# Unit 1 of the input projection in three rounded passes, the squares of x added in a tree, the bias rows made inside unit 0

## What was changed

Three things are changed. Unit 1 is split as the later units are, and its product runs as three passes over the whole unit (hi*hi, then hi*lo, then lo*hi), each pass waiting for its own operands. The squares of x are made as the pieces of x arrive and are added in pairs, in four additions, in place of one reduction over all eight chunks. The bias rows are made between chunks 3 and 4 of unit 0. The transposes of the norm's factors move from before to after unit 2's product, and VectorE makes the low parts of units 1 and 2 ahead of the reciprocal of the norm.

```diff
-UNSPLIT = 2
+UNSPLIT = 1
@@ ScalarE
-            for c in range(0, KD, 2):
-                act.activation(x_sq[:, c, :], x_raw[:, c, :], ACT.Square).then_inc(squared, 1)
+                if c != 4:
+                    for cc in (4, 6) if c == 6 else (c,):
+                        act.activation(x_sq[:, cc, :], x_raw[:, cc, :], ACT.Square).then_inc(squared[0], 1)
...
+            hi(1)
             act.wait_ge(sumsq_done, 1)
             act.wait_ge(eps_ready, 1)
             act.activation(row256[:, :], bank(4)[:, 0:T], ACT.Sqrt, bias=stat(0), scale=1.0 / D).then_inc(rms_sqrt, 1)
-            for u in range(UNSPLIT, 10):
+            for u in range(2, 10):
                 hi(u)
@@ TensorE
             for k in range(KD):
+                if k == 4:
+                    pe.wait_ge(s_relb, 32)
+                    for h in range(HEADS):
...
+                    last.then_inc(bias_mm, 1)
...
             pe.wait_ge(squares_added, 1)
             mm(bank(4)[:, 0:T], ones[:, :], x_ss, True, True).then_inc(sumsq_done, 1)
-            pe.wait_ge(s_relb, 32)
-            for h in range(HEADS):
...
-            last.then_inc(bias_mm, 1)
-            landed(pe, 1)
-            for j in range(2):
-                for k in range(KD):
-                    last = mm(bank(1)[:, j * T:(j + 1) * T], ring[:, 1, k * BLOCK + j * P:k * BLOCK + (j + 1) * P],
-                              h_t[:, k, :], k == 0, k == KD - 1)
+            for i, (w, x) in enumerate(((hi_of(1), h_hi), (hi_of(1), h_lo), (lo_of(1), h_hi))):
+                if i == 0:
+                    pe.wait_ge(h_hi_ready, 1)
+                    pe.wait_ge(hi_ready, 1)
+                elif i == 1:
+                    pe.wait_ge(h_lo_ready, 1)
+                else:
+                    wait_lo(pe, 1)
                 for k in range(KD):
+                    for j in range(2):
+                        last = mm(bank(1)[:, j * T:(j + 1) * T], w[:, k * BLOCK + j * P:k * BLOCK + (j + 1) * P],
+                                  x[:, k, :], i == 0 and k == 0 and j == 0, i == 2 and k == KD - 1,
+                                  skip_group_check=True)
             last.then_inc(unit_used, 1)
-            pe.wait_ge(row_ready, 1)
-            for b in range(TB):
-                last = pe.transpose(bank(4)[:, b * P:(b + 1) * P], row256[:, b * P:(b + 1) * P], ident[:, :])
-            last.then_inc(row_turned, 1)
...
                 columns_unit(u, b)
+                if u == 2:
+                    pe.wait_ge(row_ready, 1)
+                    for t in range(TB):
+                        last = pe.transpose(bank(4)[:, t * P:(t + 1) * P], row256[:, t * P:(t + 1) * P], ident[:, :])
+                    last.then_inc(row_turned, 1)
@@ VectorE
-            for c in range(1, KD, 2):
+            def pair(first, n):
+                chain(tt(x_sq[:, first:first + n, :], x_sq[:, first:first + n, :], x_sq[:, first + n:first + 2 * n, :],
+                         ALU.add))
+            for i, c in enumerate(range(1, KD, 2)):
                 dve.wait_ge(s_xt[x_piece[c]], 16)
                 ts(h_t[:, c, :], x_raw[:, c, :], consts[:, C_MIX + c:C_MIX + c + 1], None,
                    ALU.mult).then_inc(h_ready[1], 1)
-            for c in range(1, KD, 2):
-                tt(x_sq[:, c, :], x_raw[:, c, :], x_raw[:, c, :], ALU.mult).then_inc(squared, 1)
-            dve.wait_ge(squared, KD)
-            dve.tensor_reduce(x_ss, x_sq.rearrange("p c t -> p t c"), AX, ALU.add).then_inc(squares_added, 1)
+                if c == 5:
+                    continue
+                for cc in (5, 7) if c == 7 else (c,):
+                    tt(x_sq[:, cc, :], x_raw[:, cc, :], x_raw[:, cc, :], ALU.mult).then_inc(squared[1], 1)
+                if c == 3:
...
+                    pair(0, 2)
...
+            pair(4, 2)
+            chain(tt(x_sq[:, 0:2, :], x_sq[:, 0:2, :], x_sq[:, 4:6, :], ALU.add))
+            tt(x_ss, x_sq[:, 0, :], x_sq[:, 1, :], ALU.add).then_inc(squares_added, 1)
...
+            lo(1)
+            lo(2)
             dve.wait_ge(rms_sqrt, 1)
             dve.reciprocal(row256[:, :], row256[:, :]).then_inc(row_ready, 1)
-            lo(2)
...
```

More of the change, by code:

```diff
@@ L214, in block_kernel @@
         dve_chain, dve_tail_chain, pool_chain = sem("dve_chain"), sem("dve_tail_chain"), sem("pool_chain")
-        squared, squares_added = sem("squared"), sem("squares_added")
+        squared = [sem(f"squared{i}") for i in range(2)]
+        squares_added = sem("squares_added")
         sumsq_done = sem("sumsq_done")
@@ L493, in _ @@
             act.activation(row256[:, :], bank(4)[:, 0:T], ACT.Sqrt, bias=stat(0), scale=1.0 / D).then_inc(rms_sqrt, 1)
-            for u in range(UNSPLIT, 10):
+            for u in range(2, 10):
                 hi(u)
-                if u == UNSPLIT + 1:
+                if u == 3:
                     act.wait_ge(bias_mm, 1)
@@ L733, in _ @@
             for k in range(KD):
+                if k == 4:
+                    pe.wait_ge(s_relb, 32)
+                    for h in range(HEADS):
+                        r = slice(h % 4 * BUCKETS, (h % 4 + 1) * BUCKETS)
+                        last = mm(bank(BIAS_BANKS[h % 4])[:, h // 4 * T:(h // 4 + 1) * T],
+                                  relb[r, h:h + 1].to_broadcast([BUCKETS, P]), onehot[r, :], True, True)
+                    last.then_inc(bias_mm, 1)
                 if k in (0, 2, 4):
@@ L742, in _ @@
             mm(bank(4)[:, 0:T], ones[:, :], x_ss, True, True).then_inc(sumsq_done, 1)
-            pe.wait_ge(s_relb, 32)
-            for h in range(HEADS):
-                r = slice(h % 4 * BUCKETS, (h % 4 + 1) * BUCKETS)
-                last = mm(bank(BIAS_BANKS[h % 4])[:, h // 4 * T:(h // 4 + 1) * T],
-                          relb[r, h:h + 1].to_broadcast([BUCKETS, P]), onehot[r, :], True, True)
-            last.then_inc(bias_mm, 1)
-            landed(pe, 1)
-            for j in range(2):
+            for i, (w, x) in enumerate(((hi_of(1), h_hi), (hi_of(1), h_lo), (lo_of(1), h_hi))):
[6 more added lines that the diff above has]
+                    wait_lo(pe, 1)
                 for k in range(KD):
-                    last = mm(bank(1)[:, j * T:(j + 1) * T], ring[:, 1, k * BLOCK + j * P:k * BLOCK + (j + 1) * P],
-                              h_t[:, k, :], k == 0, k == KD - 1)
+                    for j in range(2):
+                        last = mm(bank(1)[:, j * T:(j + 1) * T], w[:, k * BLOCK + j * P:k * BLOCK + (j + 1) * P],
+                                  x[:, k, :], i == 0 and k == 0 and j == 0, i == 2 and k == KD - 1,
+                                  skip_group_check=True)
             last.then_inc(unit_used, 1)
-            pe.wait_ge(row_ready, 1)
-            for b in range(TB):
-                last = pe.transpose(bank(4)[:, b * P:(b + 1) * P], row256[:, b * P:(b + 1) * P], ident[:, :])
-            last.then_inc(row_turned, 1)
             def columns_unit(u, b):
@@ L768, in columns_unit @@
                 return last.then_inc(unit_used, 1)
-            pe.wait_ge(h_lo_ready, 1)
             for u, b in ((2, 2), (3, 3), (4, 6), (5, 7)):
@@ L1144, in _ @@
                    ALU.mult).then_inc(h_ready[1], 1)
-            for c in range(1, KD, 2):
-                tt(x_sq[:, c, :], x_raw[:, c, :], x_raw[:, c, :], ALU.mult).then_inc(squared, 1)
-            dve.wait_ge(squared, KD)
-            dve.tensor_reduce(x_ss, x_sq.rearrange("p c t -> p t c"), AX, ALU.add).then_inc(squares_added, 1)
+                if c == 5:
[3 more added lines that the diff above has]
+                if c == 3:
+                    dve.wait_ge(squared[0], 2)
+                    dve.wait_ge(squared[1], 2)
+                    pair(0, 2)
+            dve.wait_ge(squared[0], 4)
+            dve.wait_ge(squared[1], 4)
+            pair(4, 2)
+            chain(tt(x_sq[:, 0:2, :], x_sq[:, 0:2, :], x_sq[:, 4:6, :], ALU.add))
+            tt(x_ss, x_sq[:, 0, :], x_sq[:, 1, :], ALU.add).then_inc(squares_added, 1)
             dve.wait_ge(h_hi_ready, 1)
@@ L1172, in _ @@
                 lo(3 + j)
+                if j == 0:
+                    dve.wait_ge(cnt_ready, 1)
+                    for g, w in enumerate(WINDOWS):
+                        last = dve.reciprocal(inv_cnt[:, g, 0:w], inv_cnt[:, g, 0:w])
+                    last.then_inc(inv_ready, 1)
+            dve.wait_ge(row_turned, 1)
+            dve.tensor_copy(stat(2, 2), bank(4)[:, 0:T:P]).then_inc(col_ready, 1)
             for j in range(2):
```

## The computation

```python
h = rms_norm(x, norm_mix_g[i])
q, k, v, u, g = jnp.split(h @ w_in[i], cuts, axis=-1)      # w_in: 1024 x 4096
...
s_own = einsum('bhqd,bhkd->bhqk', qc, k_own) + bias_t[:, t5_causal_bucket(rel_own)]
...
x = x + merged @ w_out[i]
hf = rms_norm(x, norm_ffn_g[i])
x = x + moe_ffn(hf, ...)        # 32 experts, 4 for each token: about 400 MB of weights
x = x + sigmoid(rms_norm(x) @ w_ple_gate[i]) * (p[i] @ w_ple_proj[i])
return rms_norm(x, norm_final_g)
```

## The kernel as it stood

| what | us |
|---|---|
| time, median of 3 runs (lowest to highest) | 1118.62 (1115.76 to 1120.37) |
| the profiled execution's own time | 1114.8 |
| its span in the trace | 1113.1 |
| TensorE busy in the span | 1051.4 (94%) |
| VectorE busy | 365.1 (33%) |
| ScalarE busy | 211.2 (19%) |
| DMA, mean over the span | 396 GB/s |

### Profiler output for the unedited kernel

The page is one execution under the profiler, slowest core; times in us unless marked ns, Lnnn a source line. Parts: engine busy times, 40 slices in busy tenths (PEclk is TensorE's granted clock), DMA queues, the critical chain, the costliest instruction groups (busy, mean ns, idle before and its releaser), DMA issues.

```text
span 1113.1 us, 13253 instructions
## 1 busy us (share of the span) xinstructions
PE 1051.4 (94%) x5416; PEld 479.8 (43%) x5416; DVE 365.1 (33%) x623; ACT 211.2 (19%) x322; POOL 21.7 (2%) x34
## 2 busy tenths in 40 slices
PE   7999999999997999999999999999999999999987
PEld 6999983333332333333332333333233333333336
DVE  5547756322320222222221222212222222222236
ACT  5346623111110110111110111101011111111036
POOL 1230000000000000000000000000000000000000
PEclk9999999999998999999999999999999999999999
DMA  8675789999999999999999999999999999999991
GB/s 322 231 301 191 300 355 409 429 425 429 436 427 432 433 433 433 429 419 432 431 431 431 431 426 433 429 430 432 433 427 433 427 428 428 427 427 427 428 387 39
DMA packets 29360, 441.18 MB, mean 396 GB/s; under 512 B 3472, under 2 KB 5392, under 8 KB 7312
## 3 DMA queue, kind: packets, MB, share of 16 engines
q1 hardware_dynamic: 28752, 438.99, 93.4%
q10 hardware_dynamic: 576, 1.72, 0.4%
HBM read 438.08 MB, written 2.62 MB: 396 GB/s over the span
## 4 chain that ended last, share of the span: by engine, by line
PE 53%; DMA 42%; DVE 2%; ACT 1%; SPq 1%; issue 1%; ACTq 0%; DVEq 0%
PE ps L725 50%; DMA ring<-in_w_down 34%; DMA ring<-in_w_gate_up 7%; PE ps L984 1%; DMA ring<-in_w_o_pool 1%; PE ps L939 1%; DVE ring_split L1154 1%; DMA ring<-in_x_t 1%; ACT ring_split L490 1%; SPq L304 0%; PE ps L946 0%; DVE sel L1148 0%; PE ps L861 0%; PE ps L820 0%; DVE ring L1167 0%
## 5 line engine op out<-in xcount | busy, mean ns | idle before, releaser
L725 PE MATMUL ps<-ring,xg 128*64 128x512 f32 x2048 | 451.1, 596 | 16.1 <-DMA ring<-in_w_gate_up 16.0
L725 PEld LDWEIGHTS ps<-ring,xg 128*64 128x64 f32 x2048 | 143.5, 137 | 319.8 <-issue 288.4
L725 PE MATMUL ps<-ring,mid 128*64 128x512 f32 x1024 | 232.4, 605 | 24.3 <-DMA ring<-in_w_down 23.4
L1355 DVE TENSOR_TENSOR xg<-ps,consts 128x512 f32<-128x512 f32 x32 | 22.1, 691 | 635.8 <-PE ps L939 635.8
L725 PEld LDWEIGHTS ps<-ring,mid 128*64 128x64 f32 x1024 | 71.3, 139 | 164.3 <-issue 130.0
L597 ACT ACTIVATE gu_sb<-ps 128x1024 f32<-128x1024 f32 x32 | 32.8, 1024 | 463.2 <-PE ps L725 463.2
L1384 DVE TENSOR_TENSOR acc<-acc,ps 128x1024 f32<-128x1024 f32 x62 | 72.6, 1212 | 0.0
L725 PE MATMUL ps<-acc_split,ring_split 128*128 128x256 f32 x384 | 70.3, 284 | 1.8 <-DVE ring L1167 1.8
L725 PEld LDWEIGHTS ps<-acc_split,ring_split 128*128 128x128 f32 x384 | 60.2, 192 | 2.3 <-DVE ring L1167 2.2
L1154 DVE TENSOR_TENSOR ring_split<-ring,ring_split 128x2048 fp32r<-128x2048 f32 x22 | 51.0, 2328 | 30.2 <-ACT ring_split L490 30.2
L725 PE MATMUL ps<-hfn,pick 128*64 128x512 f32 x256 | 60.6, 593 | 0.0
(11 more groups left out here) (171 smaller groups left out, 629.2 us busy)
## 6 DMA issues: line engine op xcount, KB each, us to landing
ring<-in_w_gate_up SPq DMA_DIRECT2D x40, 4096.0 KB, 27.3
ring<-in_w_gate_up SPq DMA_DIRECT2D x40, 2048.0 KB, 29.9
ring<-in_w_down SPq DMA_DIRECT2D x20, 4096.0 KB, 20.8
ring<-in_w_down SPq DMA_DIRECT2D x20, 2048.0 KB, 23.0
ring<-in_w_gate_up SPq DMA_DIRECT2D x16, 1024.0 KB, 9.3
ring<-in_w_in SPq DMA_DIRECT2D x15, 1024.0 KB, 5.3
ring<-in_w_down SPq DMA_DIRECT2D x8, 1024.0 KB, 28.2
ring<-in_w_out SPq DMA_DIRECT2D x4, 1024.0 KB, 4.8
```

The lines of the kernel that those rows point to most:

```text
L725: return pe.matmul(o, l, r, start=start, stop=stop, **kw)
L1355: tt(xg[:, h, :, :].rearrange("p (a c) s -> p a c s", a=2), bank(6).rearrange("p (c a s) -> p a c s", c=4, a=2), consts[:, C_FFN:C_FFN + K ...
```

## Timing with the edit

New time over old: 0.9978, so close to no change.

The changed kernel takes 1115.09 us (median of 20 runs, 1113.32 to 1118.32) where the kernel before takes 1117.43 us (median of 20 runs beside them, 1115.76 to 1120.55): a ratio of 0.9978, 95% interval 0.9971 to 0.9984, so 2.3 us or 0.2% less.

What follows compares the result with a forecast made beforehand. It took TensorE to bound the kernel's start, with the experts streaming at a DMA share of 1.00. 0.90 + 1.41 + about 0.1 = 2.4 us off 1118.6 gave 1116.2 us, between 1113.5 and 1118.9.

Steps and rivals of the forecast that it cites:

- two main terms: Ahead of unit 2: 0.90 us from TensorE's wait for the squares and 1.41 us from unit 1's rounded products.
- Unit 1 in three rounded passes gives 1.41 us: Unit 1's product: 48 rounded products at 0.12 us each, 5.76 us in place of 7.17.
- The squares added in pairs take away TensorE's wait of 0.90 us: After unit 0: short additions while x arrives should have x_ss ready before unit 0 is done, removing 0.90 us.
- Moving the bias rows only moves them and gives nothing: Bias rows, 1.1 us: up to 1.1 us could fall into waits in unit 0, but nothing was counted.
- Unit 0's 8.86 us against unit 1's 7.17 could hide waits: Unit 0, same passes as unit 1: up to 1.1 us of waits possible, though records show TensorE busy nearly throughout.
- The longer chain of roundings stays off TensorE's path: Ahead of units 1 and 2: rounded weights at 15.1 us, wanted near 16; if waited for whole, 1120.3 us; slower 0.05.
- The transposes of the norm's factors leave the head, about 0.1 us: Ahead of unit 2: the transposes, a few tenths of a us, leave the head; about 0.1 us in the sum.
- The shift reaches the end nearly whole: From unit 2 to the end: loads of w_in are released by units used, so 2.4 us earlier gives 1116.2 us.

## Afterwards

### Why the prediction was right, and where its steps were not

The prediction was 1116.2 us, 2.4 us less; measured were 1115.09 us, 2.34 us less than the kernel before. The 1.1 us between the two times are the base: the three runs of the kernel before from which the forecast was counted had a median of 1118.62 us, twenty runs have 1117.43. **The main cause is TensorE's work ahead of unit 2 of the input projection: unit 1 takes 5.82 us in place of 7.17, and the 0.90 us for which TensorE waited for the squares are gone. From unit 0's first product to the end of unit 9, the stretch here called the head, it took 64.96 us before and 62.67 us after, and the difference of 2.29 us comes out at the end.** Of the forecast's two main terms one was right, and the other was put down to one part of the change where two parts give it, each by itself.

- *Unit 1 in three rounded passes gives 1.41 us.* Right in kind, a little too much: the passes took 5.82 us, and the float32 product 7.17 us in the kernel before and 7.07 us put back into the changed one. With that product back alone the kernel took 1116.41 us, a ratio of 0.9990 for the 0.9978 of the whole change. The passes are worth 1.1 to 1.3 us.
- *The squares added in pairs take away TensorE's wait of 0.90 us.* Only half right: the pairs are enough for that, but not needed. With the pairs kept and the bias rows back behind the sum, the squares were ready at 12.82 us and TensorE came to the sum at 14.81 us. With one reduction in place of the pairs and the rows inside unit 0, the kernel took 1114.54 us (0.9974, no slower than the whole change), and TensorE did not wait either: it came to the sum at 15.23 us and the reduction had ended at 14.48 us.
- *Moving the bias rows only moves them and gives nothing.* This step failed: it looked for waits inside unit 0 and overlooked the one behind it. The 1.1 us of rows, put between the halves of unit 0, bring TensorE to the sum after the squares are there, with work that has to be done anyway. With the pairs and the rows both undone TensorE waited again, 0.39 us for the reduction, besides 0.5 us of its weight loads for the last piece of w_in, and the kernel took 1116.36 us (0.9988). Beside the pairs the rows' place costs nothing that the trace shows; the kernel with the rows alone put back took 1115.84 us (0.9992, from 0.9980 to 1.0004), with runs that climb by several us in the order in which they were made. In the kernel before, the rows moved alone left no wait ahead of the sum, in an execution with a long unit 0; the time did not show it (0.9997, from 0.9988 to 1.0005). That the wait can be closed by the rows is shown; how much they bring in the mean is not.
- *Unit 0's 8.86 us against unit 1's 7.17 could hide waits.* They hide none: the products of the first 3.49 us ran at half pace, half of which is the 1.7 us.
- *The longer chain of roundings stays off TensorE's path.* Nearly right, with less room than thought: the rounded weights of unit 1 were ready at 15.31 us, and the first pass began at 15.46 us after 0.19 us in which no weights were loaded; VectorE's low parts were ready at 17.63 us for a pass that began at 19.36.
- *The transposes of the norm's factors leave the head, about 0.1 us.* Missed, and small: they stand on TensorE's path behind unit 2 with the same 0.22 us as ahead of it before.
- *The shift reaches the end nearly whole.* Right. With unit 1's products made three times the head was 11.69 us longer and the kernel 11.2 us slower by the medians (12.0 us by the ratios). The two single traces hide it: the changed kernel issued one load of w_down, an expert's second weights, at 240.07 us and the kernel before at 242.50 us, but one of a later expert at 777.97 and 777.98 us. Single executions gain and lose some microseconds in the stream; medians of 20 show what a pair of traces can't.

So the sum was right because the wait of 0.90 us was counted once, and its two ways of being closed do not add up. With the pairs but not the rows the same forecast would have held by the traces. With the rows but not the pairs it would have left out the 0.90 us, and been wrong by it; that the change had both was luck for the sum. The heads of the two traces can be compared because TensorE worked at half pace for nearly the same time in both, 3.49 and 3.45 us.

### What to carry to other kernels

When a change has several parts, ask of every wait in the list which of the parts would close it by itself: here work that has to be done anyway, put ahead of the wait, does what faster additions were written for, and the two together give no more than either. A gain in front of a stream that the DMA bounds is worth its length, if the loads are released by the work that became shorter; try that with one large shift of known size, not with two traces of a difference of 0.2%. And where a stage starts at a pace that varies, take that out before two traces are compared: here it moved the head by up to 1.2 us, half of the gain in question.

### What the runs showed of the hardware

The first products of the execution run at half pace, for a time that is not the same in every execution. Windows of TensorE's work on unit 0 in the changed kernel with the bias rows put back behind the sum (length, busy time and number of records, granted clock, DMA share, GB/s):

```profile
8.00:9.00 1.00, 1.00 (x3) 1.00 1.00 410
13.00:14.00 1.00, 1.00 (x7) 1.00 1.01 426
```

Three records touch the earlier microsecond and seven the later one, of the same kind of product. In each of the eight traces single records of unit 0 begin 0.43 us apart at first and 0.22 us apart from one moment on, between 8.5 and 11.0 us of the span. At just that moment the trace's list of granted clocks begins, with an entry of full clock: at 8.95 us in the kernel before, where the spacing changes at 8.98, at 8.54 us in the changed one (8.59), at 10.67 us in the one of the windows (10.71). For the time ahead of its first entry the list has nothing, and the column shows 1.00 there. So by their pace and by the list the first products ran at the lower of the two levels, 1.2 of 2.4 GHz, although the column does not say so. From a kernel's first product to that moment, the time at half pace, it was 3.21 to 5.61 us in the eight traces; with 3.21 us the first half of unit 0 took 5.27 us and with 5.48 us 6.39 us, where the second half took 3.72 us each time it was separate. The Trainium skill, in "TensorE: Matmul & The Clock Gate", section "Part 1: The HAM clock gate", says that the array is throttled by default and that activity releases it. The pace of these rows and the list agree.

The granted clock also falls in the stream, where the column shows it. First a product of the changed kernel's trace with an expert's w_down, then windows of it (busy time of TensorE, weight loads, VectorE, ScalarE, GpSimd, granted clock, DMA share, GB/s):

```profile
465.29 8.79 PE L728 MATMUL ps<-ring,mid 128*64 128x512 f32 x32 [2.62 <-DMA ring<-in_w_down]
```

```profile
466.00:468.00 2.00, 2.00 (x6) 0.49 (x4) 0.00 (x0) 0.00 (x0) 0.00 (x0) 0.50 1.03 442
...
472.00:474.00 2.00, 2.00 (x10) 0.43 (x6) 0.00 (x0) 0.00 (x0) 0.00 (x0) 1.00 0.23 98
```

TensorE has waited 2.62 us for w_down, and just behind the start of the product its granted clock is 0.50, so the product lasts 8.79 us where 7.09 us are the rule. The next load of w_down is issued only when it is done, at 474.12 us. Just before that the DMA has run dry: a share of 0.23 in a stream whose mean is 1.00. Two such holes are in this trace (0.23 and 0.12) and none in the one of before, where no such window from 200 to 1060 us is under 0.6. A product at the lower clock does not always make a hole, though: the kernel before has one of 8.78 us at 438.33 us without it. How much of the spread of single executions comes from these holes was not tested.
